# Eight condition buffers, a reordered mixer stage and wider background products in a hybrid decoder block

## The diff under test

The buffers of w_ada pairs go from four to eight, so that no load of a pair waits for a product; chunk 1 of x is loaded ahead of the pairs, the second half of the first weights (slot B) is asked for when pair 4 has landed (before: in the seventh step of GpSimd's loop over the pairs), and VectorE computes scale and shift in the place of GpSimd. Norms of chunks 2 and 3 move to other places among the GLU units. The depthwise conv is cut into its four channel groups (`cvg`), which go in pairs between short-conv units; ScalarE computes the square of the mean. The layer norm of chunk 3 is applied within the gate steps, and the first two gate columns do chunk 3 last. The background products become 24 of 128x1024, with two buffers, and start in gate step 4. In NORM2 each `wo` unit is followed by its own square, the scaling of the norm goes all through VectorE then ScalarE with four buffers, and the first four FFN columns run chunk by chunk. The diff, cut to its core:

```diff
 def mixer_order():
     o = [("glu", 0, 0), ("glu", 1, 0), ("glu", 0, 1), ("glu", 1, 1)]
-    o += [("u", 2, 0), ("u", 3, 0), ("u", 2, 1), ("sq", 2), ("u", 3, 1)]
-    o += sc_events(0, 0, between=[("red", 2)] + [("app", k, 2) for k in range(KD)])
-    o += sc_events(0, 1)
-    o += [("xsh", 0), ("stap",), ("u", 0, 2), ("sq", 3), ("u", 1, 2), ("u", 2, 2), ("u", 3, 2), ("red", 3)]
-    o += [("app", k, 3) for k in range(KD)]
-    o += [("conv", 0), ("xsh", 1)]
+    o += [("u", 2, 0), ("u", 3, 0), ("sq", 2), ("u", 2, 1), ("red", 2), ("stap",)] + [("app", k, 2) for k in range(4)]
+    o += [("u", 3, 1)] + [("app", k, 2) for k in range(4, KD)]
+    o += sc_events(0, 0) + sc_events(0, 1)
+    o += [("xsh", 0), ("sq", 3), ("u", 0, 2), ("u", 1, 2), ("red", 3)] + [("app", k, 3) for k in range(4)]
+    o += [("u", 2, 2)] + [("app", k, 3) for k in range(4, KD)] + [("u", 3, 2)]
+    o += [("cvg", 0, 0), ("cvg", 1, 0)] + sc_events(0, 2) + [("cvg", 2, 0), ("cvg", 3, 0), ("xsh", 1)]
     p = ln_events(0)
-    o += [("u", 0, 3), p[0], ("u", 1, 3), p[1], ("load", "A3"), ("u", 2, 3), p[2], ("u", 3, 3), p[3], ("load", "B4"), p[4], p[5]]
-    o += sc_events(0, 2) + sc_events(0, 3)
+    o += [("u", 0, 3), p[0], ("u", 1, 3), p[1], ("load", "A3"), ("u", 2, 3), p[2], p[3], ("u", 3, 3), p[4], p[5], ("load", "B4")]
+    o += sc_events(0, 3)
+    p = []
     for j in range(1, 4):
-        o += [("conv", j)]
+        o += sc_events(j, 0, after_cv=p[2:3], after_sb=p[3:4]) + [("cvg", 0, j), ("cvg", 1, j)]
+        o += sc_events(j, 1, after_cv=p[4:5], after_sb=p[5:6]) + [("cvg", 2, j), ("cvg", 3, j)]
         if j < 3:
             o += [("xsh", j + 1)]
+        o += sc_events(j, 2)
         if j == 2:
-            o += [("load", "SWO")]
-        if j == 3:
-            o += [("bg",)]
+            o += [("load", "SWO"), ("load", "CWO")]
         p = ln_events(j)
-        for r in range(4):
-            o += sc_events(j, r, after_cv=p[2 * r:2 * r + 1], after_sb=p[2 * r + 1:2 * r + 2])
-            if j == 3 and r > 0:
-                o += [("bg",)]
+        o += sc_events(j, 3, after_cv=p[0:1], after_sb=p[1:2])
         if j == 2:
-            o += [("load", "CWO"), ("load", "A5")]
+            o += [("load", "A5")]
     o += [("load", "B6")]
     return o
 def gate_order():
-    o = []
-    for m in range(KD):
-        for r in range(NR):
-            o += [("ga", m, r), ("ya", m, r), ("gb", m, r), ("yb", m, r), ("bg",)]
-        if m < NR:
+    steps = [(m, r) for m in (0, 1) for r in range(3)] + [(0, 3), (1, 3)] + [(m, r) for m in range(2, KD) for r in range(NR)]
+    p, o = ln_events(3)[2:], []
+    for n, (m, r) in enumerate(steps):
+        o += [("ga", m, r), ("ya", m, r), ("gb", m, r), ("yb", m, r)]
+        o += p[n:n + 1]
+        if n == 3:
+            o += [("bgc",)]
+        elif 4 <= n < 4 + NBG:
+            o += [("bg", n - 4)]
+        elif n == 4 + NBG:
+            o += [("bgfin",), ("xr", 0)]
+        if r == 3 and 0 < m < NR:
             o += [("xr", m)]
-        if m in (1, 3, 5):
+        if r == 3 and m in (1, 3, 5):
             o += [("load", {1: "A7", 3: "B8", 5: "A9"}[m])]
-    return o + [("bg",)] * 8 + [("load", "B10"), ("load", "C11"), ("load", "D12")]
+    return o + [("load", "B10"), ("load", "C11"), ("load", "D12")]
 def norm2_order():
-    o = [("wo", m, 0) for m in range(4)] + [("wo", m, 1) for m in range(4)] + [("wo", m, 0) for m in range(4, KD)]
-    o += [("sq2", 0)] + [("wo", m, 1) for m in range(4, KD)] + [("red2", 0), ("sq2", 1)]
-    for r in (2, 3):
-        for m in range(KD):
-            o += [("wo", m, r), ("app2", m, r - 2)]
-        o += [("red2", r - 1), ("sq2", r)]
-    o += [("gu", 0, 0), ("gu", 1, 0)] + [("app2", k, 2) for k in range(KD)]
-    o += [("gu", 0, 1), ("gu", 1, 1), ("red2", 3), ("gu", 2, 0), ("app2", 0, 3), ("gu", 3, 0), ("app2", 1, 3)]
-    o += [("gu", 2, 1), ("app2", 2, 3), ("gu", 3, 1), ("app2", 3, 3)]
-    o += [("gu", 0, 2), ("app2", 4, 3), ("app2", 5, 3), ("gu", 1, 2), ("app2", 6, 3), ("app2", 7, 3)]
+    units = [(m, r) for r in (0, 1) for m in range(4)] + [(m, r) for r in (0, 1) for m in range(4, KD)]
+    units += [(m, r) for r in (2, 3) for m in range(KD)]
+    o, apps = [], []
+    for m, r in units:
+        o += [("wo", m, r), ("sq2", m, r)] + apps[:1]
+        apps = apps[1:]
+        if (m, r) in ((5, 1), (1, 2), (1, 3)):
+            o += [("red2", r - 1)]
+            apps += [("app2", k, r - 1) for k in range(KD)]
+    for n, (j, r) in enumerate([(j, r) for r in range(NR) for j in range(4)]):
+        o += [("gu", j, r)]
+        if n == 0:
+            o += [("red2", 3)]
+            apps += [("app2", k, 3) for k in range(KD)]
+        o += apps[:2]
+        apps = apps[2:]
+    assert not apps
     return o
 def ffn_order():
...
-        wada = [f32ap(M + 64768 + i * 8192, 2048) for i in range(4)]
+        wada = [f32ap(o, 2048) for o in [M + 64768 + i * 8192 for i in range(4)] + [0, 8192, 33280, 53760]]
...
-        sqn = [bfap(M + 86016 + i * 1024, TU) for i in range(8)]
+        sqn = [[bfap(M + o + i * 1024, TU) for i in range(8)] for o in (86016, 49280)]
+        sql = sqn[0]
         rsn = [f32ap(M + 94208 + i * 2048, TU) for i in range(2)]
-        tmpn = [f32ap(M + 98304 + i * 2048, TU) for i in range(2)]
+        tmpn = [f32ap(M + o, TU) for o in (98304, 100352, 57472, 59520)]
...
-        ring_g = [f32ap(M + 63616, 256), f32ap(M + 109824, 256), f32ap(M + 110848, 256)]
-        modq = f32ap(M + 111872, 96)
+        cact_g = f32ap(0, 1024)
+        ring_g = [f32ap(4096 + i * 4096, 1024) for i in range(2)]
+        scratch_g = f32ap(12288, 1024)
+        modq = f32ap(M + 111872, NBG)
...
-                elif e[0] == "conv":
-                    r = e[1]
-                    pe.wait_ge(d_xsh, 256 * (r + 1))
-                    if r == 0:
-                        pe.wait_ge(s_stap, 1)
-                    for j in range(4):
-                        b = free_bank(("cv", j, r))
-                        for m in range(8):
-                            for i in range(4):
-                                g = j * 4 + i
-                                mm = pe.matmul(b[32 * i:32 * i + 32, :], lhsT=stap[:, (g * 8 + m) * 32:(g * 8 + m + 1) * 32],
-                                               rhs=xsh[:, g * XW + 8 - m: g * XW + 8 - m + TU], start=(m == 0), stop=(m == 7))
-                        mm.then_inc(s_conv, 1)
+                elif e[0] == "cvg":
+                    j, r = e[1], e[2]
+                    if j == 0:
+                        pe.wait_ge(d_xsh, 256 * (r + 1))
+                        if r == 0:
+                            pe.wait_ge(s_stap, 1)
+                    b = free_bank(("cv", j, r))
+                    for m in range(8):
+                        for i in range(4):
+                            g = j * 4 + i
+                            mm = pe.matmul(b[32 * i:32 * i + 32, :], lhsT=stap[:, (g * 8 + m) * 32:(g * 8 + m + 1) * 32],
+                                           rhs=xsh[:, g * XW + 8 - m: g * XW + 8 - m + TU], start=(m == 0), stop=(m == 7))
+                    mm.then_inc(s_conv, 1)
...
             def ada_pair(k):
-                i = k % 4
-                dve.wait_ge(d_wada[i][1], 16 * (k // 4 + 1))
+                dve.wait_ge(d_wada[k][1], 16)
                 if k > 0:
                     dve.wait_ge(s_ada, 2 * k)
-                product(junk[1], wada[i][:, 1024:2048], cact, mod[:, 8 + k:9 + k]).then_inc(s_ada, 1)
-                dve.wait_ge(d_wada[i][0], 16 * (k // 4 + 1))
-                product(junk[0], wada[i][:, 0:1024], cact, mod[:, k:k + 1]).then_inc(s_ada, 1)
+                product(junk[1], wada[k][:, 1024:2048], cact, mod[:, 8 + k:9 + k]).then_inc(s_ada, 1)
+                dve.wait_ge(d_wada[k][0], 16)
+                product(junk[0], wada[k][:, 0:1024], cact, mod[:, k:k + 1]).then_inc(s_ada, 1)
+                dve.wait_ge(s_ada, 2 * k + 1)
+                dve.tensor_scalar(out=gm[:, k:k + 1], in0=mod[:, 8 + k:9 + k], scalar1=bp1[:, k:k + 1],
+                                  scalar2=vecs[:, C_G1 + k:C_G1 + k + 1], op0=ALU.add, op1=ALU.mult).then_inc(s_gm, 1)
+                dve.wait_ge(s_ada, 2 * k + 2)
+                tt(mod[:, k:k + 1], mod[:, k:k + 1], vecs[:, C_BADA + k:C_BADA + k + 1], ALU.add).then_inc(s_gm, 1)
...
             for k in range(1, KD, 2):
                 square1(k, 0)
+            for k in range(KD):
+                scaled(k, 0)
             dve.wait_ge(s_silu, 1)
             dve.wait_ge(s_mz, 1)
-            ada_pair(0)
+            dve.wait_ge(s_bp1, 1)
             for k in range(KD):
-                scaled(k, 0)
-            for k in range(KD):
-                if k > 0:
-                    ada_pair(k)
-                if k == 2:
-                    for kk in range(4):
-                        scaled(kk, 1)
-                elif k == 3:
-                    for kk in range(4, KD):
-                        scaled(kk, 1)
-                if k == KD - 1:
```

(162 more changed lines are left out.)

125 lines of the change are left out of this document (50 added, 75 removed).

## What the kernel has to compute

```python
mod = silu(c) @ w_ada + b_ada                      # 6 x 1024: sh1, sc1, gt1, sh2, sc2, gt2
h = rmsnorm(x, norm1_g) * (1 + sc1) + sh1
conf_in, sc_in, gate_in = split(h @ w_in)          # 1024, 1536, 2048 columns
u = (conf_in_a + b) * sigmoid(conf_in_b + b)       # GLU, 512 channels
u = silu(layernorm(causal_dwconv31(u)))            # Conformer branch
y_a = u @ conf_w_out + conf_b_out
g_b, g_c, v = split(sc_in)                         # short-conv branch
y_b = (g_b * causal_dwconv3(g_c * v)) @ sc_w_out
ga, gb = split(sigmoid(gate_in + b_gate))
x = x + gt1 * ((ga * y_a + gb * y_b) @ w_o)
h2 = rmsnorm(x, norm2_g) * (1 + sc2) + sh2
f_g, f_u = split(h2 @ w_gu)                        # 2 x 2816
x = x + gt2 * ((silu(f_g) * f_u) @ w_down)
out = rmsnorm(x, final_g)
```

## Where the time went without the edit

| | before |
|---|---|
| median of 3 runs | 959.04 us (956.34 to 994.29) |
| the profiled execution | 958.52 us |
| its span on the slowest core (core 5) | 956.8 us |
| spans of the eight cores | 943.4 to 956.8 us |
| busy: TensorE, VectorE, ScalarE, GpSimd | 886.7, 471.7, 297.9, 69.4 us |
| in the chain that ended last: TensorE, DMA, VectorE, issue | 74%, 10%, 6%, 4% |

### One profiled run, no edit

One profiled execution on the slowest core, in us unless ns is written; L12 is line 12 of the kernel. 1 busy time (PEld: TensorE's weight loads), 2 busy tenths in 40 slices (PEclk: granted clock), 3 DMA queues, 4 the chain that ended last, 5 costly groups with the idle time before them and its releaser, 6 DMA issues.

```text
span 956.8 us, 14410 instructions; the slowest of 8 cores (943.4 to 956.8 us)
## 1 busy us (share of the span) xinstructions
PE 886.7 (93%) x4496; PEld 405.7 (42%) x4496; DVE 471.7 (49%) x857; ACT 297.9 (31%) x450; POOL 69.4 (7%) x94
## 2 busy tenths in 40 slices
PE   1478989999899899999998999999999999999996
PEld 0124434444344344444443444444444444444465
DVE  2845735666765457664855232274222541222556
ACT  3444475656322322223572111100111001112333
POOL 0430010000000000000000000000000000003342
PEclk9689999999999999999998999999999999999999
DMA  8964469251547464445131512242121311011225
GB/s 260 287 188 132 91 136 171 54 129 38 115 158 199 148 182 99 111 97 113 28 72 35 102 46 74 45 71 51 34 45 17 72 34 34 10 24 34 89 89 177
DMA packets 40649, 93.06 MB, mean 97 GB/s; under 512 B 4224, under 2 KB 27008, under 8 KB 36224
## 3 DMA queue, kind: packets, MB, share of 16 engines
q1 hardware_dynamic: 34992, 60.05, 20.7%
q0 software_dynamic: 5040, 31.57, 19.0%
q10 hardware_dynamic: 544, 0.52, 0.2%
HBM read 106.78 MB, written 8.39 MB: 120 GB/s over the span
## 4 chain that ended last, share of the span: by engine, by line
PE 74%; DMA 10%; DVE 6%; issue 4%; ACT 3%; SPq 1%; POOL 1%; DVEq 1%; ACTq 0%; POOLq 0%
PE ps L361 72%; DMA arena<-wada 8%; DVE arena L744 3%; DVE arena L741 2%; PE ps L446 2%; DVE ps L747 1%; DMA arena<-w 1%; DMA arena<-cb 1%; SPq L1122 0%; POOL arena L1022 0%; SPq L1125 0%; POOL arena L1025 0%; ACT L633 0%; ACT L584 0%; ACT L544 0%
## 5 line engine op out<-in xcount | busy, mean ns | idle before, releaser
L361 PE MATMUL ps<-arena 128*128 128x512 bf16 (+1 forms) x3912 | 839.7, 378 | 52.8 <-DVE arena L744 18.9
L361 PEld LDWEIGHTS ps<-arena 128*128 128x128 bf16 x3912 | 384.3, 99 | 507.3 <-issue 77.8
L744 DVE TENSOR_TENSOR arena<-ps,arena 128x512 bf16<-128x512 f32 (+1 forms) x156 | 107.4, 690 | 257.5 <-PE ps L361 227.2
L741 DVE SCALAR_TENSOR_TENSOR arena<-ps,arena 128x512 f32<-128x512 f32 (+2 forms) x184 | 133.1, 725 | 115.3 <-PE ps L361 89.6
L725 ACT ACTIVATE arena<-ps 128x512 f32<-128x512 f32 x88 | 52.2, 596 | 294.6 <-PE ps L361 294.6
L744 DVE TENSOR_TENSOR arena<-arena 128x512 f32<-128x512 f32 (+3 forms) x130 | 87.8, 696 | 33.8 <-ACT arena L546 15.0
L741 DVE SCALAR_TENSOR_TENSOR arena<-arena 128x512 f32<-128x512 f32 (+2 forms) x90 | 65.1, 738 | 17.3 <-ACT arena L607 7.4
L747 DVE SCALAR_TENSOR_TENSOR ps<-arena 128x256 f32<-128x256 f32 (+1 forms) x112 | 52.4, 468 | 39.3 <-DMA arena<-wada 24.1
L1003 POOL DMA_DIRECT2D arena<-w x22 | 11.7, 535 | 559.3 <-PE ps L361 540.4
L656 ACT ACTIVATE arena<-ps,arena 128x512 f32<-128x512 f32 x32 | 22.0, 687 | 69.4 <-PE ps L361 45.0
L662 ACT ACTIVATE arena<-ps,arena 128x512 f32<-128x512 f32 x32 | 22.0, 687 | 48.2 <-PE ps L361 44.3
(11 more groups left out here) (54 smaller groups left out, 193.1 us busy)
## 6 DMA issues: line engine op xcount, KB each, us to landing
arena<-w POOLq DMA_DIRECT2D x22, 1024.0 KB, 9.5
arena<-wada SPq DMA_DIRECT2D x96, 128.0 KB, 2.5
arena<-arena SPq DMA_DIRECT2D x64, 130.0 KB, 2.9
arena<-xc SPq DMA_DIRECT2D x8, 1024.0 KB, 10.0
arena<-wada SPq DMA_DIRECT2D x16, 512.0 KB, 17.2
arena<-xc SPq DMA_DIRECT2D x4, 2048.0 KB, 11.4
arena<-wd POOLq DMA_DIRECT2D x8, 768.0 KB, 6.7
outT<-arena SPq DMA_DIRECT2D x12, 512.0 KB, 2.8
```

Of the source, the lines that this page charges most:

```text
L361: last = pe.matmul(out, lhsT=w, rhs=m, start=(i == 0), stop=(i == len(pairs) - 1))
L741: return dve.scalar_tensor_tensor(out=out, in0=in0, scalar=scalar, in1=in1, op0=op0, op1=op1)
L744: return dve.tensor_tensor(out=out, in0=in0, in1=in1, op=op)
```

## A guess before measuring

TensorE was taken to bound the kernel after the start, so only its gaps and lowered clock could be won: 9 + 4 + 7 + 5.5 = 25.5 us, from 959.0 to 933.5 us, range 922 to 946 us.

## On the chip

Slower: a run takes 1.3% more time than it did.

The changed kernel takes 968.82 us (median of 4 runs, 966.28 to 977.72). The ratio to the kernel before is 1.0132, with a 95% interval of 1.0091 to 1.0174: it is 1.3% slower, where 2.7% faster was forecast. The profiled execution took 969.79 us, with spans of 956.5 to 968.2 us. In some executions of every kernel here, the one before included, the cores of one die or of both show a lower granted clock for a long stretch and the time is longer; the ratios and, unless said, the stages leave these out.

The account below looks back on a forecast made before the run.

Parts of the forecast that it names:

- The mixer: Mixer, 75 to 125 us: TensorE idles 2.4 and 4.0 us; earlier norms of chunks 2 and 3 should return 4 us.
- later mixer gaps were small: Mixer: cutting the conv in pairs was claimed to add little, as TensorE's later gaps there are small; no size given.
- The start: Kernel start: earlier slot B load, eight buffers and the shorter scale-and-shift path were claimed to win 9 us together.
- The wait for slot B: Start: TensorE's 5.65 us wait after the streamed matmuls should go with slot B's load asked for when pair 4 lands.
- the 3.5 us: Start: eight buffers and the shorter scale-and-shift path win only about 3.5 us more, as the same bytes must arrive first.
- The gates: Gates, 300 to 400 us: 24 wide products, each asked for two steps ahead, should return 7 of 8.1 us lost.
- The second norm: Second norm, 500 to 550 us: 6.3 us lost; squares beside each unit and four columns by chunk should return 5.5 us.
- the end would not change: End of the kernel: claimed to be unchanged, with no gain or loss counted.
- slow wide pieces: Gates, way to slower: 512 KB pieces landing in 17.2 us give about 1031 us; slower by over 2% had chance 0.04.

## Review

### Why the prediction was wrong

**The main cause.** 933.5 us were forecast (922 to 946) and 968.82 measured, 959.04 before. The changed order of the mixer issues two weight loads of 1 MB (SWO and CWO) while the 16 shifted copies of chunk 2 are under way, and one more (A5) at the end of those of chunk 3. Copies that land in 2.5 to 3.2 us when issued ahead of the loads then take up to 15.2 us; the depthwise conv of chunk 2 waits 8.3 us for them on the slowest core and that of chunk 3 another 3.1 us, and TensorE's granted clock falls to 0.50 (1.2 GHz) for 10 and 3 us around them. With these three loads held until the copies had landed, and nothing else changed, the kernel took 956.56 us, against 968.70 us for the changed kernel on the same chip. Those 12.1 us are more than the whole loss: without the collision the change is 0.3% faster than before (interval 0.1 to 0.5%).

Of chunk 2's 16 copies the 11 issued ahead of the two loads landed in 2.5 to 3.2 us, the five behind them in 11.4 to 15.2. In the stretch 173 to 198 us the copies' queue moved 2.13 MB in 2,304 packets and the loads' queue 2.10 MB in 288, so that a copy of 130 KB and a load of 1 MB both have 144 packets. While both were at work the two queues moved equal numbers of packets and not equal bytes (184 to 194 us on the slowest core; packets, MB, share of the 16 DMA engines' time; q0 has the loads, q1 the copies):

```profile
q0 software_dynamic: 230, 1.75, 94.5%
q1 hardware_dynamic: 217, 0.21, 7.6%
```

So a copy needed as long as a load: the loads landed at 190.2 and 196.2 us, the first two delayed copies at 191.6 and 196.0, and the other three by 197.9. The Trainium skill, "DMA: Bandwidth & Descriptors", section "Queues, rings and completion order", says that each DMA engine goes round the queues it has work for and drains a whole packet before it switches. The trace agrees as far as the equal numbers go (230 and 217); no run here shows the single turns.

**The mixer was forecast to gain 4 us and lost 11.0.** The prediction looked for gaps of TensorE that the change closes, and put what the new order does behind the first conv at nearly nothing, since later mixer gaps were small. This is the step that failed: it never asked which loads the new order releases beside which copies, and that cost waits of 8.3 and 3.1 us with the low clock behind them. Two things moved together: SWO's load now has to wait for a slot that it shares with the first short-conv weights, which puts it into the copies' time; and three short-conv units instead of four stand between the copies and the conv. In the kernel before, the two loads had gone out at 141.5 and 145.6 us; only the end of the second (164.2 us) met the first copy of chunk 2 (160.0 us), which took 4.6 us. With the loads alone moved into the copies' time there, its copies took up to 16.6 us and its conv waited 4.4 us; with the short distance alone (the loads held until the copies have landed) no conv waited for a copy. The moved norms removed the wait of 4.0 us behind the first conv, about what was forecast, and new ones took it back: 2.9 us ahead of the statistics of chunk 3, 0.9 and 1.1 us in two others, and up to 2.9 us for the weights of the second short-conv group, which the new order needs 8.5 us after it asks for them. With the loads held, the mixer stage of 175.5 us is 1.7 us under that of before.

**The start was forecast to gain 9 us and lost 1.8.** The wait for slot B went, as forecast. But the start is bound by bytes: DMA is at 1.00 in 25 to 50 us in both traces. Slot B's 1 MB, asked for at 44.7 us instead of 52.8, took bandwidth from the last w_ada pairs, whose last pieces then landed 2.7 to 4.5 us apart (before: 1.2 to 1.7) and ended at 60.3 instead of 53.7 us. Behind the last w_ada piece stand a product, the scale and shift, h and eight matmuls, some 6 us; behind slot B stands nothing. The prediction counted the wait that ends last and not what the earlier load delays. With slot B asked for after the last pair, the last piece landed at 53.0 us, and the first unit started at 60.6 to 61.4 us on four cores and at 65.0 to 66.1 us on the others. The streamed matmuls then ended at 58.4 to 60.2 us against 57.7 to 58.7 before, so the 3.5 us that eight buffers and the shorter scale-and-shift path were to win did not come at all. Whether chunk 1 of x, now loaded ahead of the pairs, used them up is not shown.

**The gates were forecast to gain 7 us and lost 3.6.** TensorE's waits for VectorE did go (6.6 us on the slowest core before, none after). But the size came from the slowest core alone: its gates took 178.2 us before, those of the others 168.9 to 175.7. And the change put four Silu steps between Sigmoids, with two table loads of 1.28 us for each: a step took 8.04 us in place of 5.2. With the four Silu steps moved ahead of the gates the stage fell from 177.3 to 173.2 us. At 4.65 matmuls per us, the rate of a stretch without gaps, the 768 of the stage need 165.2 us; of the 8.0 us above that, 4.5 were the one wait for ScalarE that is left, and 3.4 (an estimate) the 6.8 us at a clock of 0.50 behind it. By this estimate the 7 us forecast for the wide products were there to be had and the Silu steps took them; no run shows the stage without such a wait. The Trainium skill, "ScalarE: Activation LUTs", section "What ACT_TABLE_LOAD costs", gives about 1283 ns for the load, and the trace agrees (1.28 us).

**The second norm was right.** Forecast 5.5 us, measured 5.7: squares beside each unit and four columns by chunk let TensorE run through, 233 matmuls in 50 us in place of 203. The forecast that the end would not change (413.4 and 413.3 us) and the small chance given to slow wide pieces were right as well: the 22 issued in the gates landed in 3.5 to 9.5 us (median 4.8), less than the 10.3 us of the two steps they have. No run put the three repairs (held loads, a late slot B, Silu ahead of the gates) together.

### What to carry to other kernels

When an order changes, list every DMA that its waits now release and lay it against the copies that someone waits for next: a big load among small copies delayed them by 12 us here, and the waiter had 3 us to spare. When a stage is bound by bytes, let that transfer land last which has the shortest chain behind it. And before a function is moved between others on ScalarE, count the table loads.

### What the runs showed of the hardware that was not expected

- A copy of 130 KB in packets of under 2 KB lands in 2.5 to 3.2 us when no load is beside it and in up to 15.2 us (16.6 with the loads moved in the kernel before) when it is issued behind two loads of 1 MB from the other queue. The two queues moved equal numbers of packets meanwhile (217 and 230 in 10 us), so the small ones got 0.21 of 1.96 MB.
- The granted clock of TensorE has a third value beside 0.50 and 1.00: 0.81, on six of eight cores for 162 us in one run, on four of eight in another, and for 4 or 15 us from about 77 us on in two more. With the 162 us the mixer stage took 193.5 to 194.1 us, and 172.6 and 176.3 on the two cores without. The Trainium skill, "TensorE: Matmul & The Clock Gate", section "Seeing it yourself", tells of a peak-current limit of 13/16 for all four cores of a die. The number agrees (0.81); that it takes a whole die does not: cores 0 and 1 had no stretch at 0.81 while cores 2 and 3 had one of 162 us.
- These stretches began 4 to 19 us after the last stretch at 0.50 of the start. On core 2 in the run with the 162 us TensorE had been busy for the whole 4 us before, and it still was when the clock came back at 232.7 us.
